# Fewer identity products at the start, and an earlier scaling and split of the second half of the heads

## The edit

`WARM` goes from 24 to 13: 26 instructions in place of 48. In ScalarE's code the copy of the second half's high part moves up ahead of a weight block's copy and of four copies of the state; in VectorE's code the scaling and the split of the second half move up ahead of that weight block's split.

```diff
-WARM = 24
+WARM = 13
 ...
                 gate(1)
                 high(USE[r, "hT", 0], 1, 0)
                 act.preload_act_table_set(LN_EXP)
+                high(USE[r, "hT", 1], 1, 1)
                 prep(b0 + 23)
                 prep(b0 + 24)
                 if r == 0:
 ...
-                high(USE[r, "hT", 1], 1, 1)
                 for g in range(1, 6):
                     prep(b0 + 24 + g)
 ...
                 h_scaled(0)
                 gated(1)
                 h_low(0)
+                h_scaled(1)
+                h_low(1)
                 prep(b0 + 23)
                 prep(b0 + 24)
-                h_scaled(1)
-                h_low(1)
                 for g in range(1, 4):
                     prep(b0 + 24 + g)
```

## The computation

```python
proj = rmsnorm(x, g_norm) @ w_in                       # D = 1024; q, k, v, o and the gates
...
h = h * lax.rsqrt(jnp.mean(h * h, axis=-1, keepdims=True) + NORM_EPS)
h = h.reshape(B, T, D_MODEL) * g_out.astype(jnp.float32) * jax.nn.sigmoid(o.astype(jnp.float32))
out = h.astype(x.dtype) @ w_out                        # 1024 x 1024
...
x = x + out                                            # then rmsnorm and the FFN
```

## Baseline

| what | value |
|---|---|
| time, median of 3 runs (lowest to highest) | 409.11 us (408.96 to 409.51) |
| the profiled execution: its own time / its span | 408.92 us / 407.2 us (core 6, the slowest) |
| spans of cores 0 to 7 | 405.8, 406.4, 406.5, 405.3, 405.4, 406.5, 407.2, 406.6 us |
| PE, PEld, DVE, ACT, POOL busy | 394.5, 320.5, 269.0, 254.2, 43.9 us |
| moved by DMA | 112.18 MB, mean 276 GB/s |

### One profiled run, no edit

The page is one execution under the profiler, slowest core; times in us unless marked ns, Lnnn a source line. Parts: engine busy times, 40 slices in busy tenths (PEclk is TensorE's granted clock), DMA queues, the critical chain, the costliest instruction groups (busy, mean ns, idle before and its releaser), DMA issues.

```text
span 407.2 us, 5943 instructions; the slowest of 8 cores (405.3 to 407.2 us)
## 1 busy us (share of the span) xinstructions
PE 394.5 (97%) x2195; PEld 320.5 (79%) x2195; DVE 269.0 (66%) x411; ACT 254.2 (62%) x394; POOL 43.9 (11%) x70
## 2 busy tenths in 40 slices
PE   7999999999999999999999999999999999999991
PEld 7877568888566989889898766757779979899980
DVE  3636978526468677766566867496878776765482
ACT  4678775423866777575467754595756776656461
POOL 2530050000122011010101000001000110101200
PEclk9999999999999999999999999999999999999996
DMA  7999999910389999999999999999999999999301
GB/s 222 281 333 336 334 321 301 299 63 0 103 238 293 278 342 333 340 330 324 317 338 340 328 315 312 313 328 311 244 337 326 315 327 330 330 335 330 108 9 56
DMA packets 31607, 112.18 MB, mean 276 GB/s; under 512 B 3880, under 2 KB 3912, under 8 KB 31568
## 3 DMA queue, kind: packets, MB, share of 16 engines
q1 hardware_dynamic: 29808, 107.23, 81.4%
q0 software_dynamic: 1472, 4.18, 4.1%
q10 hardware_dynamic: 288, 0.29, 0.2%
HBM read 109.80 MB, written 1.89 MB: 274 GB/s over the span
## 4 chain that ended last, share of the span: by engine, by line
PE 81%; DVE 9%; ACT 5%; issue 3%; POOL 1%; DVEq 0%; POOLq 0%; ACTq 0%
PE banks L846 19%; PE banks L773 8%; PE banks L775 8%; PE banks L774 8%; PE banks L786 6%; PE banks L881 5%; PE banks L880 5%; PE banks L879 5%; DVE wlo L639 5%; PE banks L792 2%; PE banks L1260 2%; ACT whi L1298 2%; PE banks L1218 1%; PE banks L984 1%; PE banks L1049 1%
## 5 line engine op out<-in xcount | busy, mean ns | idle before, releaser
L639 DVE TENSOR_TENSOR wlo<-wraw,whi 128x1024 fp32r<-128x1024 f32 x127 | 154.7, 1245 | 62.1 <-ACT whi L1298 60.9
L1298 ACT ACTIVATE whi<-wraw 128x1024 fp32r<-128x1024 f32 x127 | 130.6, 1052 | 33.0 <-PE banks L1051 11.5
L846 PE MATMUL banks<-xf,wraw 128*128 128x128 f32 x704 | 82.2, 275 | 0.0
L846 PEld LDWEIGHTS banks<-xf,wraw 128*128 128x128 f32 x704 | 80.9, 192 | 0.7
L773 PE MATMUL banks<-whi,xh 128*128 128x512 f32 (+1 forms) x160 | 64.8, 405 | 0.6 <-DVE xh L1731 0.5
L775 PE MATMUL banks<-whi,xh 128*128 128x512 f32 (+1 forms) x160 | 61.3, 383 | 0.0
L774 PE MATMUL banks<-wlo,xh 128*128 128x512 f32 (+1 forms) x160 | 61.3, 383 | 0.0
L786 PE MATMUL banks<-wraw,xf 128*128 128x512 f32 x96 | 44.7, 598 | 0.3 <-issue 0.2
L773 PEld LDWEIGHTS banks<-whi,xh 128*128 128x128 f32 x160 | 30.1, 188 | 9.5 <-issue 3.5
L774 PEld LDWEIGHTS banks<-wlo,xh 128*128 128x128 f32 x160 | 30.2, 189 | 6.8 <-issue 1.3
L879 PE MATMUL banks<-whi,hb 128*128 128x512 f32 x88 | 35.4, 403 | 0.0
(11 more groups left out here) (286 smaller groups left out, 515.0 us busy)
## 6 DMA issues: line engine op xcount, KB each, us to landing
wraw<-in_a SPq DMA_DIRECT2D x44, 512.0 KB, 12.4
wraw<-in_v SPq DMA_DIRECT2D x44, 512.0 KB, 13.3
wraw<-in_d SPq DMA_DIRECT2D x32, 512.0 KB, 11.7
wraw<-in_e SPq DMA_DIRECT2D x12, 512.0 KB, 13.3
wraw<-in_wo SPq DMA_DIRECT2D x8, 512.0 KB, 18.8
wraw<-in_wv SPq DMA_DIRECT2D x8, 512.0 KB, 18.7
wraw<-in_out SPq DMA_DIRECT2D x8, 512.0 KB, 15.0
wraw<-in_ka SPq DMA_DIRECT2D x8, 512.0 KB, 12.3
```

The lines of the kernel that those rows point to most:

```text
L639: ve.tensor_tensor(wlo[:, s, :], wraw[:, b % NRAW, :], fb(whi[:, s, :]), ALU.subtract).then_inc(w_split, 1)
L846: ins = mm(out["v"][:, cut(i, P)], wraw[:, b % NRAW, cut(k, P)], xf[:, k, :], start=(k == 0), stop=(k == KT - 1))
L1298: a(whi[:, s % NSP, :], wraw[:, c % NRAW, :], ACT.Copy).then_inc(w_high, 1)
```

## Measured

The kernel needs nearly the same time, 0.27% more.

The change makes the kernel slower: the ratio of the times after to those before is 1.0027, with a 95% interval of 1.0018 to 1.0036, or 1.1 us on 409.2 (23 executions of each). The plain median after is 410.9 us; it is raised by 9 executions in which some cores were held at a lower clock throughout, and the ratio leaves these out. The profiled execution took 409.66 us, with a span of 407.8 us (before: 408.92 and 407.2).

A forecast was written before the change was run, and what follows sets the result against it. The prediction took TensorE to bound the kernel at both places, the start and the heads' second half. It summed 409.1 - 0.9 (heads) - 0.3 (start) = 407.9 us, with a range of 406.6 to 410.0 us.

The forecast's parts named there:

- TensorE bounds the kernel at both places: At the start and at the heads' second half, TensorE, busy 394.5 of 407.2 us, shifts all that follows by starting earlier.
- The second half of the heads split early: Second place: split ends near 114.4 us, next product follows at about 117.0 instead of 117.75, float32 block 0.2 earlier; 0.9 us.
- The weight block's split that is pushed back: Second place: the weight block's split delayed by the reordering has until 119 us, so it adds nothing.
- Fewer identity products: Start: core 6's real products could begin up to 2.4 us earlier, core 1 gains nothing; about 0.3 us taken.
- The named way to the other side: Start: an idle core runs first real products at half clock some 5 us, losing 2.5 us: 410.7 us; slower had 0.18.
- The clock row: Kernel's end, core 6: clock falls from 2.4 towards 1.2 GHz inside 400 to 402 us, about 2 us after TensorE's last product.

## Afterwards

### Why the prediction was wrong

The forecast was 407.9 us, faster by 1.2 us, out of 0.9 us from the heads and 0.3 us from the start. Measured was 0.27% slower, 1.1 us. Each part by itself measured slower and not faster, the reordering clear of noise and the shorter identity work at its edge.

- **TensorE bounds the kernel at both places, and what it starts earlier should shift all that follows.** It held locally only. At each place the next wait stood close behind: the second weight block's split, done at 13.7 to 15.4 us in the kernel before, depending on the core, and the addition to the residual right after the output projection's first blocks. An earlier start shifts what follows only up to the next thing that arrives on its own time.
- **The second half of the heads split early: 0.9 us on every core.** This is the main failed step. The split ended in time (at 115.1 us, and the forecast said 114.4), TensorE's wait of 0.52 us for it went, and the float32 block came 0.2 us sooner behind the turn, as forecast. But the forecast has no term for GpSimd, and does not ask why the split took 1.72 us when the same shape took 0.68 us a few us earlier. It was slow because GpSimd added to the state at the same time. The new order did not remove that work; it moved it onto the splits of two weight blocks, which took 3.60 us in place of 2.35, and TensorE then waited 1.39 us for the residual's sum. The stretch from the turn of the second half to the first plain FFN block went from 12.08 to 12.55 us. With the additions left out it was 11.35 us in the old order and 11.32 us in the new one, and the time was 0.8 and 0.9 us below before. So the additions cost 0.7 us of this stretch in the old order and 1.2 us in the new one, and the new order by itself is worth nothing. With the reordering alone the kernel took 0.8 us more than before (ratio 1.0020, 1.0002 to 1.0037). No way to the other side in the prediction named this loss.
- **The weight block's split that is pushed back has until 119 us, so it adds nothing.** True of that block, and beside the point. The two blocks behind it were split in time as well (the last by 121.0 us, ahead of products that began at 122.1 us or later); the addition to the residual, behind them in VectorE's order, was not in time, and TensorE waited for it.
- **Fewer identity products: some 0.3 us on the slowest core.** Most cores did gain, the slowest did not. With 26 identity instructions in place of 48 and nothing else changed, the mean span of all cores fell by 0.4 us, while the slowest core's rose by 0.3 us, and the time by 0.4 us (ratio 1.0009, 0.9999 to 1.0018). The forecast also took the time at which a core's input arrives from one execution: on core 6 the first split ended at 7.75 us before and at 9.19 us after.
- **The named way to the other side, a core that waits for its input and loses its clock, did happen, and it is about half of the loss.** It was put at 2.5 us and 410.7 us. After the change two cores that waited 1.8 and 2.3 us for the first input fell from 2.4 to 1.2 GHz for about 3.4 us of real products, and their spans were 407.8 us, the longest; a third waited 3.1 us and kept its clock. With 12 identity instructions the time is 1.0 us above before; with 26 and 12 more in the gap it is that of before. The size was less than forecast: the fall lasts 3.4 us and not 5, and such a core reached its second weight block at 16.48 us, only 0.54 us later than the latest core before.

The clock row was read from the end of the kernel, where it fell 2 us after the last product. The Trainium skill says of it, in "TensorE: Matmul & The Clock Gate", section "What's actually happening", that "the default state is throttled, and activity releases the throttle". The traces agree: the first identity instructions ran at 6 to 7 in a us and later ones at 11 to 12, the 48 of them had the clock at its higher level for the first 24 real products on all cores before, and with 12 the real products of every core were at half-clock length for some us.

The sum that came: 0.5 us from the heads on every core, and 0.54 us from the start on the slowest (the second block reached at 16.48 us in place of 15.94), together 1.0 us, of 1.1 measured. That the sum comes out so well is in part luck: the start's term is from two single executions, whose spans end only 0.6 us apart. The main cause of the slower time is thus twofold: GpSimd's additions moved onto VectorE's splits ahead of the residual's sum (0.5 us by the stretch, 0.8 by the time), and idle time ahead of the first products, behind which the clock of some cores fell (0.4 us by the time, 0.5 by the traces). The first is shown by leaving the additions out, in both orders. For the second the clocks speak: in 12 of the 14 compared executions after the change the slowest core had a mean clock of 0.990 or lower, and no core had in 28 executions of the kernel before. Its share of the time, 0.4 us with an interval from 0 to 0.7, is less certain, and part of it is plain waiting for the second weight block: with 26 identity instructions alone, one of the longest spans was that of a core that waited 2.6 us there.

### What to carry to other kernels

An instruction that takes longer than others of its shape, as 1.72 us against 0.68 us here, may be delayed by a neighbour: look for the neighbour before pricing a reordering, since the delay goes with it and not with the instruction. Warm-up work on TensorE is sized by the latest core's inputs and not by the median's, because the slowest core is the time: here removing 22 instructions helped most cores and the kernel still took 0.4 us more, at the edge of noise. And take the arrival of inputs from several executions. After each wait that a change removes, look for the next one: the gain is at most the distance to it.

### What the runs showed of the hardware

GpSimd and VectorE held each other up one instruction at a time, in both directions. After the change, on core 6, the two rows by duration (min/median/max, first and last start) are

```profile
L639 DVE TENSOR_TENSOR wlo<-wraw,whi x3: 1226/1462/2218, 115.4 to 118.8; 128x1024 fp32r<-128x1024 f32 x3
```

```profile
L2393 POOL TENSOR_TENSOR state<-num,state x2: 1188/1629/2070, 116.6 to 117.9; 64x516 f32<-64x516 f32 x2
```

The second addition began at 117.9 and took 2.07 us in place of 1.19, as if it stood still until VectorE's split of 117.44 to about 118.8 was done; the last split began at 118.8 and took 2.22 us in place of 1.23, until about 1.1 us after that addition ended near 119.95. Neither slowed down by a share; each lost about what the other had left to do. The Trainium skill's page "SBUF — State Buffer", section "Who interferes with whom", states that the pair of ports that VectorE shares with GpSimd is an exclusive lock, and that a VectorE instruction with two SBUF inputs contends with a GpSimd instruction that reads SBUF. By that rule the one that starts first holds the other up for its whole length, and the trace agrees.

The clock could fall after quite short idle times: behind waits of 1.83 and 2.28 us at the start with the change, of 1.80 and 1.88 us where only the identity instructions were 26 in place of 48, and of 1.86 us where 12 more stood behind a wait for the first weight half. On four cores (one after the change, two with 26 identity instructions alone, one with 12) it fell only 0.8 to 1.2 us after the real products had begun. Each of these falls lasted about 3.4 us by the granted clock. It did not fall on core 3 after the change, which waited 3.10 us. At the kernel's end it fell 2 us after the last product on core 6 and about 4 us on core 0. So the length of the wait alone doesn't tell whether a core loses its clock.
